# Three attention sweeps: the gate projection's matmuls are issued behind the transposes of the preceding unit

## The chip, the cores and the metric

The kernel runs on one core of one Trainium2 chip. The metric is the device time of that core in microseconds (us), lower is better. A core has engines that each run their own instruction stream in order and meet only at semaphores: TensorE (PE in the profile, its weight loads PEld), VectorE (DVE), ScalarE (ACT), GpSimd (POOL), and SyncE (SP), which here starts most of the DMA transfers.

## The reference

Two layers of a decoder trunk over 512 tokens of width 1024. In each layer a normalised and modulated copy h of the residual stream is projected by one wide matrix. Its columns feed four token mixers side by side (a gated linear recurrence, multi-head latent attention MLA, differential attention, sliding-window attention SWA) and 4096 gate logits. The branch outputs are multiplied by the sigmoid of the gates, summed and projected; a mixture of 16 experts follows.

```python
def causal_probs(q_blk, k, q_start, scale):
    s = jnp.einsum('bqhd,bkhd->bhqk', q_blk, k).astype(jnp.float32) * scale
    ...
    return jax.nn.softmax(s, axis=-1)

def diff_mixer(...):
    ...
        p1 = causal_probs(q_blk[:, :, :, 0], k1, start, scale)
        p2 = causal_probs(q_blk[:, :, :, 1], k2, start, scale)
        return jnp.einsum('bhqk,bkhd->bqhd', (p1 - lam * p2).astype(v.dtype), v)
...
        branch = jnp.einsum('bsnw,nwd->bsnd', ys, w_branch[l])
        gate = jax.nn.sigmoid(gates.reshape(B, S, N_BRANCH, D))
        merged = jnp.sum(gate * branch, axis=2)
```

What matters here: the scores of a query tile, their row maximum, the exponential, for differential attention the weighted difference of two softmaxes, the transposed probabilities, and the product with the values. The gate logits `h W_gate` depend on none of that; they are plain matmul work that can be put anywhere in the layer.

## The kernel before

All work is float32. Each engine has its own Python function that writes out its whole instruction stream; all of them walk the same list `SCHEDULE` (line 162), which holds three steps `("sweep", MLA)`, `("sweep", DIFF)` and `("sweep", SWA)`. The stream of each engine is a fixed order; an engine that waits on a semaphore holds back everything behind it in its own stream.

A sweep goes over units. A unit is one head and one tile of 128 queries: MLA has 8 heads x 4 tiles = 32 units, DIFF 4 x 4 = 16, SWA 32. A unit of tile t covers t + 1 key blocks of 128 (SWA: at most two). On PE, `sweep` (line 964) runs in iteration n:

- `scores(s, n)` (line 915): waits until the score bank is free, then q k^T of unit n. DIFF writes two banks, 6 and 7, in every unit; MLA and SWA take bank 6 or 7 in turn.
- `gates(kind, n, units)` (line 751): this unit's share of the gate logits. One step is one matmul of 128 x 128 weights by 512 tokens (each float32 matmul is recorded as two MATMULs). `GATE_SLOTS` gives 32 steps to MLA (1 for a unit), 80 to DIFF (5 for a unit), 64 to SWA (2 for a unit).
- `turn_probs(s, n - 1)` (line 931): transposes the probabilities of the unit before. For MLA and SWA it waits for that unit's exponential (the score bank's `emptied`), for DIFF it waits for `probs_ready`.
- `values(s, n - 2)` (line 946): probabilities times values of the unit two before, from the copy that ACT made of the transposes.

On DVE, `sweep` (line 1838) runs `rowmax(s, n)` (line 1778: the mask is added, the negated row maximum is taken; twice for DIFF, once for each bank) and then, for DIFF, `combine(n - 1)` (line 1800: the two sums are inverted, the first probabilities scaled, the second subtracted; its last instruction gives `probs_ready`):

```python
                    if n < s.units:
                        rowmax(s, n)
                    if s.kind == "diff" and 1 <= n <= s.units:
                        combine(n - 1)
```

On ACT, `sweep` (line 1411) runs `exps(s, n)` (line 1398: the exponential of unit n, once `rowmax_ready` has come), then the copy of gate chunks that are full (line 1346), then the copy of the transposes of unit n - 1 (line 1419). POOL has no work inside a sweep. SP loads the gate weights into a ring of four slots and stores the gate logits to DRAM.

Ahead of the SWA sweep every engine but PE goes through `("dif_post", 0)`, the norm of the differential attention's output; PE has nothing there.

Of the kernel before, what the change touches and what calls it, by code (L numbers as in the profile page):

```python
# [171 lines left out]
def share(kind, n, units):  # L172

    steps = 2 * NC * GATE_SLOTS[kind]
    if kind == "hgrn":
        return tuple(min(steps, m // 3 * NC + (0, 3, 6)[m % 3]) for m in (n, n + 1))
    return steps * n // units, steps * (n + 1) // units
# [8 lines left out]
def build(nc, a, out, rate):  # L186

    with ExitStack() as ctx:
# [166 lines left out]
        def bank(b, n=512):  # L355
            return ps[:, b, 0:n]
# [4 lines left out]
        def tt(t):  # L361
            return slice(t * P, (t + 1) * P)
# [284 lines left out]
        def _(eng):  # L647
# [4 lines left out]
            def alone():  # L652

                eng.sem_inc(waited, 1)
# [5 lines left out]
            def later(sem):  # L660
                owed.append(sem)

            def free(b):

                eng.wait_ge(emptied[b], p.so_far(emptied[b]))
                eng.wait_ge(handed[b], p.so_far(handed[b]))

            def mm(o, lhsT, rhs, start=True, stop=True, last=False, transpose=False):

                if transpose:  # L670
                    ins = nc.tensor.transpose(o, lhsT, rhs)  # L671
                else:
                    ins = nc.tensor.matmul(o, lhsT, rhs, start=start, stop=stop)  # L673
                if owed and not last:
                    ins.then_inc(owed[0], p.gives(owed.pop(0)))
                return ins

            def turn(o, src, k=P, last=False):
                return mm(o, src, ident[0:k, 0:k], last=last, transpose=True)
# [6 lines left out]
            def slot():  # L686

                j = ring_at.next()
                eng.wait_ge(slot_loaded[j], p.so_far(slot_loaded[j]))
                return j  # L690

            def w3(j, n):
                return ring[:, j, 0:NC * n].rearrange("p (k n) -> p k n", k=NC)
# [57 lines left out]
            def gates(kind, n, units):  # L751

                banks = (3,) if kind == "hgrn" else (4, 5)
                lo, hi = share(kind, n, units)
                if lo == 0:
                    for b in banks:
                        free(b)
                        alone()
                for at in range(lo, hi):
                    c, k = divmod(at, NC)  # L760
                    b = banks[c % len(banks)]
                    if at % (2 * NC) == 0:
                        held["gate"] = slot()
                    if k == 0 and c >= len(banks):
                        eng.wait_ge(gates_copied, p.next(gates_copied))
                    w = w3(held["gate"], 256)
                    ins = mm(bank(b), w[:, k, tt(c % 2)], H[:, k], k == 0, k == NC - 1, last=k == NC - 1)
                    if k == NC - 1:
                        ins.then_inc(gates_done, p.gives(gates_done))
                        if c % 2:  # L770
                            later(slot_used[held["gate"]])
# [143 lines left out]
            def scores(s, n):  # L915
                t, h, kt = s.tile(n), s.head(n), s.blocks(n)
                keys = slice(kt[0] * P, (t + 1) * P)
                w = len(kt) * P
                if s.kind == "mla":
                    parts = [(mlaQ[0:QKD, h, tt(t)], mlaK[0:QKD, h, keys])]  # L920
                elif s.kind == "diff":
                    parts = [(difQ[r, h, tt(t)], difK[r, h, keys]) for r in (slice(0, HD), slice(HD, P))]
                else:
                    r = slice((h // 4) * HD, (h // 4 + 1) * HD)
                    parts = [(swaQ[r, h % 4, tt(t)], swaK[r, keys])]
                for b, (q, k) in zip(s.banks(n), parts):
                    free(b)
                    mm(bank(b, w), q, k, last=True).then_inc(filled[b], p.gives(filled[b]))
                    p.mark((handed if s.kind == "diff" else emptied)[b])

            def turn_probs(s, n):
                if s.kind == "diff":
                    eng.wait_ge(probs_ready, p.next(probs_ready))
                else:
                    eng.wait_ge(emptied[s.banks(n)[0]], p.so_far(emptied[s.banks(n)[0]]))
                b = 2 + n % 2
                free(b)
                kt = s.blocks(n)
                for i in range(len(kt)):
                    last = i == len(kt) - 1  # L940
                    ins = turn(ps[:, b, tt(i)], probs[n % 2][0][:, tt(i)], last=last)
                    if last:
                        ins.then_inc(filled[b], p.gives(filled[b]))
                        p.mark(emptied[b])

            def values(s, n):
                t, h, kt = s.tile(n), s.head(n), s.blocks(n)
                eng.wait_ge(emptied[2 + n % 2], p.so_far(emptied[2 + n % 2]))
                b = t % 2
                if s.first(n):  # L950
                    free(b)
                d = DV if s.kind == "diff" else HD
                for i, k in enumerate(kt):
                    v = {"mla": lambda: mlaV[:, k, h * d:(h + 1) * d],
                         "diff": lambda: DVt[:, k, h * d:(h + 1) * d],
                         "swa": lambda: SQKV[:, k, 640 + (h // 4) * d:640 + (h // 4 + 1) * d]}[s.kind]()
                    end = i == len(kt) - 1
                    last = end and s.last(n)
                    ins = mm(ps[:, b, h * d:(h + 1) * d], probsT[n % 2][:, i], v, i == 0, end, last=last)
                    if last:  # L960
                        ins.then_inc(filled[b], p.gives(filled[b]))
                        p.mark((handed if s.kind == "diff" else emptied)[b])

            def sweep(s):
                for n in range(s.units + 2):
                    if n < s.units:
                        scores(s, n)
                        gates(s.kind, n, s.units)
                    if 1 <= n <= s.units:
                        turn_probs(s, n - 1)  # L970
                    if n >= 2:
                        values(s, n - 2)
                eng.wait_ge(gates_copied, p.next(gates_copied, 2))
                alone()
# [14 lines left out]
            def do(step, i):  # L989
# [32 lines left out]
                elif step == "swa_turn":  # L1022
                    eng.wait_ge(gained, p.next(gained, 4))
                    for t in range(NT):
                        free(2)
                        for k in range(4):
                            last = k == 3
                            ins = turn(ps[:, 2, tt(k)], SQKV[:, t, tt(k)], last=last)
                            if last:
                                ins.then_inc(filled[2], p.gives(filled[2]))  # L1030
                                p.mark(emptied[2])
                        free(3)
                        turn(ps[:, 3, 0:P], SQKV[:, t, 512:640], last=True).then_inc(
                            filled[3], p.gives(filled[3]))
                        p.mark(emptied[3])
                elif step == "sweep":
                    sweep(i)
                elif step == "section":
                    section(4)
                elif step == "ada":  # L1040
                    ring_at.next(2)
                elif step == "dif_y":
                    later(sweeps_done)
                    y_turn(y_tok["diff"], 2)
                elif step == "swa_y":
                    y_turn(y_tok["swa"], 3)
# [1479 lines left out]
```

## Time and profile before

| | |
|---|---|
| median of 3 runs | 2851.31 us (2850.01 to 2853.7) |
| profiled execution: its own time | 2850.2 us |
| its span, first to last instruction | 2848.4 us |
| granted TensorE clock, mean share of full speed | 0.924 |
| PE busy | 2493.0 us, 88% of the span |
| DVE, ACT, POOL busy | 36%, 25%, 17% |

How to read it: busy times are of one profiled execution; its own time lies 1.8 us above its span and 1.1 us below the median of the runs. A row of the timeline gives start, duration, engine, line, operation, output<-inputs, shapes, count, and in brackets the idle time before and what ended it. Consecutive matmuls overlap in the record, so the pace of PE is read from start to start. The three sweeps of the first layer lie at 516 to 586 us (MLA), 654 to 752 us (DIFF) and 752 to 856 us (SWA); those of the second layer stand some 1406 us later.

### The profile page before, as it was taken

Reading aid. Unit: us, or ns where it says so; the run is one execution under the profiler, and the core shown is the slowest. Engines: PE = TensorE matmul, PEld = TensorE weight load, DVE = VectorE, ACT = ScalarE, POOL = GpSimd, SP = SyncE. Lnnn points to the kernel's source line nnn. Section 1 sums busy time; section 2 is a strip of 40 time slices with the busy share of each in tenths; the row PEclk is TensorE's granted clock in tenths of the full one; section 3 lists DMA queues with packets and bytes.
Section 4 is the critical chain, followed back from the end, with each engine's and each line's share of the span. In section 5 each row is a group of like instructions: output and inputs, shape, how many; then the busy total and the mean of one; then the engine's idle time right before and its main releaser. Section 6 shows DMA issues by size and latency. Waiting matters only on the chain.

```text
span 2848.4 us, 28347 instructions
## 1 busy us (share of the span) xinstructions
PE 2493.0 (88%) x10206; PEld 1670.0 (59%) x10206; DVE 1024.6 (36%) x2147; ACT 710.2 (25%) x1531; POOL 480.0 (17%) x465
## 2 busy tenths in 40 slices
PE   4899997999998886999768999979899987879996
PEld 2486675774453364776535866756744533667774
DVE  6306653443433323111163166433444343221113
ACT  2203322333332112111112133224323401211111
POOL 1003324010001130113100033330200022101230
PEclk7999998999999997999969999989999998979997
DMA  7122131231215633872161212221322253448502
GB/s 218 59 70 60 49 112 51 79 93 49 67 38 182 206 133 137 309 266 71 58 204 59 69 49 64 93 93 39 91 71 67 81 189 133 171 179 303 211 8 89
DMA packets 203432, 325.03 MB, mean 114 GB/s; under 512 B 32032, under 2 KB 165024, under 8 KB 187552
## 3 DMA queue, kind: packets, MB, share of 16 engines
q1 hardware_dynamic: 180656, 301.13, 31.4%
q0 software_dynamic: 19296, 19.98, 2.2%
q10 hardware_dynamic: 3344, 2.12, 0.2%
q8 instruction: 84, 1.38, 0.2%
q14 instruction: 52, 0.43, 0.1%
HBM read 348.28 MB, written 47.19 MB: 139 GB/s over the span
## 4 chain that ended last, share of the span: by engine, by line
PE 79%; DVE 9%; DMA 4%; issue 3%; ACT 2%; SPq 2%; POOL 1%; ACTq 0%; POOLq 0%; DVEq 0%
PE ps L673 74%; PE ps L671 5%; DVE spare L1657 2%; DMA ring<-in_ada_w 2%; SPq L499 1%; DVE ssq L1767 1%; DVE M_rounded L1644 1%; DMA M<-h_rows,find_i 1%; DVE X L2127 1%; DVE SC L1657 1%; DMA Y<-y_rows 0%; DMA ring<-in_w_in 0%; ACT Y L1396 0%; DMA bias_row<-in_router_bias 0%; DVE spare L1660 0%
## 5 line engine op out<-in xcount | busy, mean ns | idle before, releaser
L673 PE MATMUL ps<-H,ring 128*128 128x512 f32 x1280 | 620.9, 620 | 26.3 <-issue 21.1
L673 PE MATMUL ps<-ring,H 128*128 128x256 f32 (+1 forms) x1920 | 415.1, 379 | 15.7 <-DMA ring<-in_w_in 15.7
L673 PEld LDWEIGHTS ps<-H,ring 128*128 128x128 f32 x1280 | 235.2, 195 | 289.7 <-issue 271.4
L673 PEld LDWEIGHTS ps<-ring,H 128*128 128x128 f32 x1920 | 363.5, 193 | 66.4 <-DMA ring<-in_w_in 16.5
L673 PE MATMUL ps<-Y,ring 128*128 128x512 f32 x512 | 232.1, 613 | 50.1 <-DVE SC L2069 46.4
L673 PEld LDWEIGHTS ps<-Y,ring 128*128 128x128 f32 x512 | 99.7, 197 | 178.2 <-issue 174.7
L2422 POOL TENSOR_TENSOR Y<-M,Y 128x512 f32<-128x512 f32 x56 | 83.9, 1504 | 600.2 <-ACT Y L1534 554.8
L2241 DVE TENSOR_TENSOR SC<-SC,ps 128x256 f32<-128x256 f32 x46 | 19.4, 422 | 357.2 <-ACT SC L1606 357.2
L673 PE MATMUL ps<-Y,M 128*128 128x256 f32 x576 | 133.1, 388 | 14.0 <-ACT M L1598 11.8
L673 PE MATMUL ps<-ring,M 128*128 128x256 f32 x576 | 129.1, 381 | 7.1 <-ACT M L1598 6.5
L2440 POOL TENSOR_TENSOR M<-M,SC 128x512 f32<-128x512 f32 x48 | 60.4, 1264 | 433.9 <-DVE SC L2069 433.9
L1407 ACT ACTIVATE SC<-ps,nmax 128x256 f32<-128x256 f32 (+3 forms) x192 | 94.2, 492 | 154.1 <-DVE nmax L1792 154.1
L673 PEld LDWEIGHTS ps<-Y,M 128*128 128x128 f32 x576 | 109.7, 194 | 32.8 <-ACT M L1598 15.0
L673 PEld LDWEIGHTS ps<-ring,M 128*128 128x128 f32 x576 | 108.4, 190 | 23.3 <-ACT M L1598 8.3
L1657 DVE SCALAR_TENSOR_TENSOR spare<-ring,cact,spare 128x256 f32<-128x256 f32 x280 | 118.8, 498 | 0.0
L671 PEld LDWEIGHTS ps<-ident,SC 128*128 128x128 f32 (+1 forms) x452 | 62.5, 154 | 87.0 <-issue 73.0
L2358 POOL TENSOR_TENSOR DQK<-DQK,rows 128x512 f32<-128x512 f32 x24 | 30.5, 1270 | 475.4 <-DVE DQK L1769 474.8
L673 PEld LDWEIGHTS ps<-Y 64*128 64x128 f32 x896 | 86.4, 190 | 40.4 <-issue 27.3
L1789 DVE TENSOR_TENSOR ps<-ps,cmask 128x128 f32<-128x128 f32 x128 | 38.0, 296 | 186.0 <-PE ps L673 185.7
L1606 ACT ACTIVATE SC<-ps 128x256 f32<-128x256 f32 x46 | 17.6, 383 | 339.8 <-PE ps L673 339.8
L673 PE MATMUL ps<-Y 64*128 64x128 f32 x896 | 97.3, 288 | 4.2 <-POOL Y L2422 4.2
L671 PE MATMUL ps<-ident,SC 128*128 128x128 f32 (+1 forms) x452 | 84.7, 275 | 13.7 <-ACT SC L1407 11.4
(349 smaller groups left out, 3435.0 us busy)
## 6 DMA issues: line engine op xcount, KB each, us to landing
ring<-in_w_in SPq DMA_DIRECT2D x272, 256.0 KB, 4.2
ring<-in_ada_w SPq DMA_DIRECT2D x192, 256.0 KB, 5.0
ring<-in_w_branch SPq DMA_DIRECT2D x64, 256.0 KB, 4.8
Y<-in_moe_w_gate SPq DMA_DIRECT2D x16, 1024.0 KB, 6.4
ring<-in_moe_w_up SPq DMA_DIRECT2D x16, 1024.0 KB, 5.9
gate_logits<-CM SPq DMA_DIRECT2D x44, 256.0 KB, 2.4
DVt<-gate_logits SPq DMA_DIRECT2D x8, 1024.0 KB, 7.1
SQKV<-gate_logits SPq DMA_DIRECT2D x8, 1024.0 KB, 8.1
```

The costliest lines, as they stand in the source:

```text
L499: eng.dma_start(dst, src).then_inc(slot_loaded[j], p.gives(slot_loaded[j], 16))
L671: ins = nc.tensor.transpose(o, lhsT, rhs)
L673: ins = nc.tensor.matmul(o, lhsT, rhs, start=start, stop=stop)
L1407: act(probs[n % 2][i][:, 0:w], bank(b, w), ACT.Exp, bias=nmax[:, n % 2, i:i + 1], accum_out=total).then_inc((handed if s.kind == "diff" el ...
L1644: v.tensor_tensor(y, x, h.bitcast(F32), ALU.subtract).then_inc(act_ready, p.gives(act_ready))
L1657: ins = v.scalar_tensor_tensor(out=part[i], in0=w[i][:, k], scalar=cact[:, k:k + 1], in1=part[i], op0=ALU.mult, op1=ALU.add)
L1767: v.tensor_reduce(ssq[:, 0:n], tmp, AX, ALU.add).then_inc(sums_ready, p.gives(sums_ready))
L1789: v.tensor_tensor(ps[:, b, tt(t)], ps[:, b, tt(t)], cmask[:, :], ALU.add).then_inc(vector_step, p.gives(vector_step))
L2127: ins = v.scalar_tensor_tensor(out=X[:, c, tt(t)], in0=ps[:, 4 * (t % 2) + c // 4, tt(c % 4)], scalar=mod[:, 5 * NC + c:5 * NC + c + 1], i ...
L2358: ins = eng.tensor_tensor(x, x, g, ALU.mult)
L2422: eng.tensor_tensor(hgQs[i], hgQ[:, pr], hgE[i], ALU.mult).then_inc(qs_ready[i], p.gives(qs_ready[i]))
L2440: eng.tensor_tensor(m, m, SC[:, 4 + i], ALU.add).then_inc(added[i], p.gives(added[i]))
```

## The change

In PE's `sweep` the call of `gates` moves from directly behind `scores` to behind `turn_probs`. Nothing else is changed, on no engine.

```diff
                 for n in range(s.units + 2):
                     if n < s.units:
                         scores(s, n)
-                        gates(s.kind, n, s.units)
                     if 1 <= n <= s.units:
                         turn_probs(s, n - 1)
+                    if n < s.units:
+                        gates(s.kind, n, s.units)
                     if n >= 2:
                         values(s, n - 2)
```

## Rows read from the trace of the kernel before

**Rows 1.** The page: busy time of each engine, and the last chain by engine.
```profile
PE 2493.0 (88%) x10206; PEld 1670.0 (59%) x10206; DVE 1024.6 (36%) x2147; ACT 710.2 (25%) x1531; POOL 480.0 (17%) x465
...
PE 79%; DVE 9%; DMA 4%; issue 3%; ACT 2%; SPq 2%; POOL 1%; ACTq 0%; POOLq 0%; DVEq 0%
```

**Rows 2.** Windows over the three sweeps, layer 1: stretch, length, busy by engine, granted clock.
```profile
516.20:586.10 69.90, 69.90 (x357) 46.56 (x354) 27.76 (x70) 32.23 (x101) 0.00 (x0) 1.00 0.12 39
654.10:751.80 97.70, 97.23 (x345) 48.72 (x344) 44.59 (x131) 31.14 (x93) 0.00 (x0) 1.00 0.24 71
751.80:850.10 98.30, 92.59 (x330) 49.86 (x329) 37.52 (x108) 37.68 (x137) 5.05 (x4) 0.97 0.13 41
```

**Rows 3.** Timeline of one DIFF unit of tile 2: gates, mask, combine, transposes.
```profile
703.93 4.56 PE L673 MATMUL ps<-H,ring 128*128 128x512 f32 x10
704.03 0.30 DVE L1789 TENSOR_TENSOR ps<-ps,cmask 128x128 f32<-128x128 f32 x1 [3.14 <-PE ps L673]
...
705.63 0.16 DVE L1808 RECIPROCAL dr<-dl 128x2 f32<-128x2 f32 x1
...
706.48 0.62 DVE L1815 SCALAR_TENSOR_TENSOR SC<-SC,dr 128x384 f32<-128x384 f32 x1
...
708.32 0.49 PE L671 MATMUL ps<-ident,SC 128*128 128x128 f32 x3
```

**Rows 4.** Timeline, DIFF units of tiles 0, 1 and 3: gates' start, combine's last instruction.
```profile
664.43 4.56 PE L673 MATMUL ps<-H,ring 128*128 128x512 f32 x10
...
666.31 0.35 DVE L1815 SCALAR_TENSOR_TENSOR SC<-SC,dr 128x128 f32<-128x128 f32 x1
...
691.93 4.56 PE L673 MATMUL ps<-H,ring 128*128 128x512 f32 x10
...
694.14 0.48 DVE L1815 SCALAR_TENSOR_TENSOR SC<-SC,dr 128x256 f32<-128x256 f32 x1
...
743.70 4.56 PE L673 MATMUL ps<-H,ring 128*128 128x512 f32 x10
...
746.58 0.75 DVE L1815 SCALAR_TENSOR_TENSOR SC<-SC,dr 128x512 f32<-128x512 f32 x1
```

**Rows 5.** Timeline, MLA units of tile 0: gates, end of the exponential, next gates.
```profile
520.19 1.02 PE L673 MATMUL ps<-H,ring 128*128 128x512 f32 x2
...
521.32 0.19 ACT L1407 ACTIVATION_READ_ACCUMULATOR SC<-ps,nmax 128x1 f32 x1
...
521.61 1.02 PE L673 MATMUL ps<-H,ring 128*128 128x512 f32 x2
```

**Rows 6.** Timeline, SWA units of tile 2: gates, end of the exponential, next gates.
```profile
802.80 1.98 PE L673 MATMUL ps<-H,ring 128*128 128x512 f32 x4
...
804.58 0.19 ACT L1407 ACTIVATION_READ_ACCUMULATOR SC<-ps,nmax 128x1 f32 x1
...
805.95 1.99 PE L673 MATMUL ps<-H,ring 128*128 128x512 f32 x4
```

**Rows 7.** Timeline, start of the SWA sweep: second unit's gates, exponential, first transpose.
```profile
754.55 1.98 PE L673 MATMUL ps<-H,ring 128*128 128x512 f32 x4
...
762.00 0.19 ACT L1407 ACTIVATION_READ_ACCUMULATOR SC<-ps,nmax 128x1 f32 x1
...
762.24 0.47 PE L671 MATMUL ps<-ident,SC 128*128 128x128 f32 x1 [5.71 <-ACT SC L1407]
```

**Rows 8.** Windows over idle gaps of PE outside the sweeps and what followed them.
```profile
214.88:218.00 3.12, 0.01 (x1) 0.05 (x1) 0.70 (x2) 3.02 (x5) 0.00 (x0) 1.00 0.00 0
218.10:224.90 6.80, 6.80 (x24) 4.70 (x24) 4.89 (x6) 2.91 (x7) 2.80 (x2) 0.50 0.52 154
...
1071.47:1074.75 3.28, 0.01 (x2) 0.03 (x1) 1.82 (x4) 2.18 (x4) 0.00 (x0) 1.00 0.00 0
1074.95:1078.25 3.30, 3.30 (x5) 0.58 (x4) 3.30 (x6) 3.30 (x6) 0.00 (x0) 0.50 0.00 0
...
1291.48:1297.00 5.52, 2.49 (x16) 2.22 (x16) 1.38 (x2) 0.98 (x2) 3.03 (x3) 1.00 0.19 71
```

## The prediction

> **What bounds the kernel now.** I read the page first. PE is busy for 88% of the span and carries 79% of the chain that ended last [rows 1], so the question in any stretch is whether PE has a hole in it. The windows over the sweeps come next, because the change touches nothing outside them. In MLA, PE is busy for all of 69.90 us and in DIFF for 97.23 of 97.70 us, both at the full granted clock; in SWA it is busy for 92.59 of 98.30 us, and the 5.71 us that are missing are one gap at the sweep's start [rows 2, 7]. DVE and ACT are below half busy in all three. So the sweeps are bound by PE as it stands, PE has nothing left to win there by a new order, and moving instructions inside PE's stream can only keep the time or open holes. Whether it opens them is read from the timeline: what has PE's transposes to wait for, and what work stands ahead of them.
>
> **What moves.** No instruction is added or removed, no transfer and no semaphore. Before, PE's order is scores(n), gates(n), turn(n - 1), values(n - 2); after, scores(n), turn(n - 1), gates(n), values(n - 2). The gate matmuls no longer lie between a unit's scores and the transposes of the unit before. They now lie between those transposes and the values, where no row shows a wait to be covered. Queued behind turn(n - 1) when it waits are gates(n), values(n - 2) and scores(n + 1), so a late turn delays all of PE. SP's and POOL's queues are not passed: SP loads gate weights and stores logits by semaphores that come a little later, and in DIFF the units get longer, so both gain slack. ACT copies full gate chunks one iteration later than their matmuls, so that wait keeps its cover too. I take these at nothing.
>
> **DIFF: the stall.** This is the main term. In DVE's stream rowmax(n) stands ahead of combine(n - 1), and rowmax(n) needs scores(n). The timeline of a tile-2 unit shows it: the gates start at 703.93, which is where the scores end for PE; the mask starts at 704.03, the first instruction of combine only at 705.63, and its last ends at 706.48 + 0.62 = 707.10, which is 3.17 us behind the scores [rows 3]. DVE had idled 3.14 us ahead of that mask, waiting for these scores, so the chain isn't late for another reason. Now it is hidden: PE runs gates until the transposes start at 708.32, 4.39 us after the scores, 1.2 us later than they need. After the change nothing stands between, and PE waits.
>
> The same reading for the other tiles, from the gates' start to the end of combine: tile 0, 664.43 to 666.66, 2.23 us; tile 1, 691.93 to 694.62, 2.69 us; tile 3, 743.70 to 747.33, 3.63 us [rows 4]. From the release to the first transpose I add 0.1 us, since a transpose that waited for ACT started 0.05 us after its release, at 762.24 against 762.19 [rows 7], and its weight load is no longer hidden. Sixteen units stall except in the first iteration, which has no turn; the turn of the last unit comes behind the last gates as before and keeps its cover. So 15 stalls in a layer: 3 x 2.33 + 4 x 2.79 + 4 x 3.27 + 4 x 3.73 = 46.2 us. In the first unit of tiles 1 to 3, combine still works on the narrower unit, which takes some tenths off; I take 46 us, and 92 us for two layers. Nothing takes these back: scores(n + 1) needs the exponential of n, which in this order is done during gates(n), and everything behind the sweep waits for PE.
>
> **DIFF: the clock.** The stalls are long enough to matter to TensorE's clock. In the trace a gap of 3.12 us at the full clock was followed by 6.80 us at half (granted 0.50 of full speed, the 1.2 GHz level), one of 3.28 us by 3.30 us at half, and one of 2.45 us by no fall: that whole stretch shows 1.00 [rows 8]. The stall of tile 0 lies below the gap without a fall, those of tiles 1 to 3 from between the two to well above. I count a fall behind each of the 12 stalls of tiles 1 to 3 and none behind the 3 of tile 0, 24 falls in two layers. A fall costs half the PE time that lies in it: 3.30 x 0.5 = 1.65 us for the short one, 6.80 x 0.5 = 3.4 us for the long one. Behind each stall stand ten wide MATMULs, and the short fall is filled by wide ones too (5 in 3.30 us, against 24 in the 6.80 us of the long one) [rows 3, 8], so I stay near the lower price: 2.1 us, 24 x 2.1 = 50 us. The bounds are 0 (no fall) and 30 x 3.4 = 102 us.
>
> The Trainium skill, "TensorE: Matmul & The Clock Gate", section "HAM oscillation — how this bites in real kernels", describes a kernel in which a wait behind every burst of matmuls put each next burst back at half rate. By that rule every stall is followed by a fall, which would make this term 30 x 2.1 = 63 us and the time 13 us longer, still inside the forecast's own range below; rows 8 agree for two of the three gaps.
>
> **MLA.** Turn(n - 1) waits for the exponential. From the gates' start the exponential of a tile-0 unit ends after 521.51 - 520.19 = 1.32 us, and the next scores end after 521.61 - 520.19 = 1.42 us [rows 5]; without gates in between, the transposes are released about as PE arrives. Later tiles have more PE work in a unit. I take 2 us for both layers, for the first unit, whose gates are not behind it yet, and for tenths in tile 0; bounds 0 and 5 us (0.15 us in each of 32 units of the first two tiles).
>
> **SWA.** In steady state the exponential ends 804.77 - 802.80 = 1.97 us after the scores, and the next scores end after 3.15 us [rows 6]: covered by 1.2 us, cost 0. At the sweep's start it is different. PE now runs the gates of the second unit, 1.98 us, while DVE and ACT are still in the norm of DIFF's output, and then idles until 762.24 [rows 7]. After the change these gates stand behind that wait, so the 1.98 us are added; 3.96 us if all of it falls under the half clock. I take 2 us, 4 us for two layers.
>
> **Sum.** 92 + 50 + 2 + 4 = 148 us. The profiled execution took 2850.2 us, 1.1 us below the median of the runs; against the median the forecast is 2851.3 + 148 = 2999 us, 5.2% slower. Its own range is 2976 to 3025 us: stalls between 88 and 96 us, the clock between 40 and 70 us.
>
> **Rivals.** *The clock stays up.* The gaps of rows 8 stand in other stages; here dense matmuls lie on both sides of every stall. Then 92 + 2 + 4 = 98 us, 2949 us. Against it: the gaps of 3.12 and 3.28 us fell. Chance 0.14, with partial forms up to 2976 us.
>
> *The clock falls long behind every stall.* A long fall reaches into the next stall's surroundings, and all 30 pay 3.4 us: 92 + 102 + 8 = 202 us, 3053 us. Against it: the stretch most like the gates recovered in 3.30 us. Chance 0.12.
>
> *The stall doesn't come about, since combine(n - 1) runs ahead of rowmax(n).* What it needs, the exponential of n - 1, is done before scores(n), and DVE idles 3.14 us there [rows 3]. If DVE took whichever is ready first, the turn would find its input waiting, DIFF would cost nothing, and MLA and SWA alone would leave 2851 + 6 = 2857 us; at the lower bounds of these two terms, 0 and no added gates, 2851 us, not slower. The point that decides is whether the first instruction of combine starts ahead of the scores' end. Against it: it starts 1.60 us after the mask, in the written order. Chance 0.02.
>
> *The change doesn't do what it says:* PE issues the gate matmuls past the waiting turn, and the time stays at 2851 us. For it: weight loads are recorded ahead of the matmuls in front of them. Against it: at 762.24 PE stood idle for 5.71 us behind one waiting transpose, with scores and gates of the next unit queued behind it [rows 7]. Chance 0.02. The same page of the Trainium skill, section "Step-by-step: what each phase is for", says that only weight loads are pulled ahead and that matmuls keep program order, which speaks against this rival too.
>
> **How the numbers follow.** The forecast has 0.69, the remaining 0.01 goes to something unseen that makes it faster. The range should hold the forecast and most of the rival with the clock up, and the lower part of the long falls: 2947 to 3035 us. A measurement of this kernel can tell about 0.2%, 5.7 us, from no change. Slower by more than that: 0.69 + 0.14 + 0.12 = 0.95. Within it: the two rivals without a stall, 0.04. Faster: 0.01.
>
> **What would show it right or wrong.** In DIFF of the changed kernel each turn should show an idle time of PE released by DVE line 1815, 2.3 us in tile 0 rising to 3.7 us in tile 3, 15 in a layer; the first layer's DIFF sweep should grow from 97.7 to about 169 us, with a granted clock well below 1.00. MLA and steady SWA should keep their length within 1 us, and the gap at the SWA sweep's start should grow by 2 us to 7.7. DIFF at its old length, or a stall released by ACT, would make the stall term wrong; DIFF some 144 us long at clock 1.00 would make the clock term wrong.

## The result and the profile after

The changed kernel takes 2980.3 us (median of 4 runs, 2978.0 to 2983.3) against 2850.7 us for the kernel before: 1.0455 times its time, 95% interval 1.0437 to 1.0473, slower by 129.6 us. The forecast was 2999 us in a range of 2947 to 3035 us.

The page of the changed kernel, against [rows 1]: busy by engine, the last chain by engine, and the group of the transposes, whose idle time now stands at its end.

```profile
PE 2528.1 (85%) x10206; PEld 1687.2 (57%) x10206; DVE 1025.8 (34%) x2147; ACT 706.3 (24%) x1531; POOL 480.1 (16%) x465
...
PE 77%; DVE 11%; issue 4%; DMA 4%; ACT 2%; SPq 2%; POOL 1%; ACTq 0%; POOLq 0%; DVEq 0%
...
L671 PE MATMUL ps<-ident,SC 128*128 128x128 f32 (+1 forms) x452 | 95.4, 301 | 105.5 <-DVE SC L1816 87.7
```

The instruction counts are the same. (Lines behind the edit have moved by one: combine's last instruction is line 1816 here, 1815 before.) PE waits 87.7 us for that one line, which released nothing that PE waited for before. PE is busy 35 us longer with the same number of instructions; the windows below show the slower clock behind it.

The windows over MLA, DIFF of layer 1, and DIFF of layer 2, against [rows 2], and below them the windows on one stall (idle, behind it, later):

```profile
513.50:585.50 72.00, 71.87 (x370) 48.51 (x369) 27.80 (x70) 33.83 (x103) 0.00 (x0) 1.00 0.12 41
651.70:816.00 164.30, 120.45 (x346) 58.82 (x345) 44.60 (x131) 31.19 (x93) 0.00 (x0) 0.84 0.15 43
...
2122.70:2285.70 163.00, 119.14 (x346) 57.99 (x345) 44.61 (x131) 31.17 (x93) 0.00 (x0) 0.85 0.15 43
...
731.85:735.00 3.15, 0.01 (x1) 0.01 (x1) 2.89 (x8) 1.24 (x4) 0.00 (x0) 0.88 0.00 0
735.00:740.90 5.90, 5.90 (x10) 2.81 (x11) 0.00 (x0) 0.49 (x1) 0.00 (x0) 0.50 0.00 0
741.20:744.00 2.80, 2.80 (x12) 1.28 (x10) 0.69 (x1) 0.00 (x0) 0.00 (x0) 1.00 0.00 0
```

DIFF grew from 97.7 to 164.3 us in the first layer and to 163.0 us in the second, by 66.6 and 65.3 us, and its granted clock fell from 1.00 to 0.84 and 0.85. Both layers of DIFF together carry 132 us, all of the loss. MLA's window holds some matmuls of its neighbours; from its first scores to the start of its last transpose it took 70.0 us instead of 69.5, in each layer.

The timeline of the unit around that stall, weight loads left out, against [rows 3]:

```profile
730.93 0.92 PE L673 MATMUL ps<-M 64*128 64x384 f32 x4
731.88 0.30 DVE L1790 TENSOR_TENSOR ps<-ps,cmask 128x128 f32<-128x128 f32 x1 [7.64 <-PE ps L673]
...
733.48 0.15 DVE L1809 RECIPROCAL dr<-dl 128x2 f32<-128x2 f32 x1
...
734.32 0.62 DVE L1816 SCALAR_TENSOR_TENSOR SC<-SC,dr 128x384 f32<-128x384 f32 x1
734.99 0.90 PE L671 MATMUL ps<-ident,SC 128*128 128x128 f32 x3 [3.15 <-DVE SC L1816]
735.69 7.14 PE L673 MATMUL ps<-H,ring 128*128 128x512 f32 x10
```

The reader is to see the same chain on DVE as before (mask, two maxima, combine: 3.06 us from 731.88 to 734.94), now with nothing of PE beside it. The transposes start 0.05 us behind the release, after 3.15 us of idle time, and the gates, 4.56 us before, take 7.14 us: the granted clock stands at 0.50 from the stall's end to 740.9. In the stall's own row it is 0.88, so it fell before the stall ended.

The list of PE's waits in DIFF of layer 1 counts them:

```profile
PE ps L671 <- DVE SC L1816: 43.9, 15, 3.6
```

In SWA the gap at the start grew as the rows below show, but steady units became shorter. From the timeline of PE: the start, against [rows 7], and the gates of two units in a row, against [rows 6].

```profile
826.41 0.48 PE L671 MATMUL ps<-ident,SC 128*128 128x128 f32 x1 [7.62 <-ACT SC L1408]
...
910.97 1.88 PE L673 MATMUL ps<-H,ring 128*128 128x512 f32 x4
...
914.07 1.88 PE L673 MATMUL ps<-H,ring 128*128 128x512 f32 x4
```

From the first scores of SWA to the first matmul of the merge behind it, layer 1, before (first line) and after:

```profile
751.80:863.20 111.40, 104.02 (x393) 57.51 (x393) 40.61 (x117) 45.05 (x155) 5.05 (x4) 0.97 0.15 48
...
816.00:926.70 110.70, 101.42 (x393) 56.91 (x393) 40.68 (x117) 42.97 (x155) 5.05 (x4) 0.97 0.15 47
```

### The profile page after: what moved, and what is told of

It reads as the page before. It is cut to its first block, busy times and chain, and to the rows that moved or that the text cites. A ratio compares the mean times of both kernels' runs of the same rounds, so it can differ in the third digit from the quotient of the medians.

```text
span 2976.3 us, 28347 instructions
## 1 busy us (share of the span) xinstructions
PE 2528.1 (85%) x10206; PEld 1687.2 (57%) x10206; DVE 1025.8 (34%) x2147; ACT 706.3 (24%) x1531; POOL 480.1 (16%) x465
## 4 chain that ended last, share of the span: by engine, by line
PE 77%; DVE 11%; issue 4%; DMA 4%; ACT 2%; SPq 2%; POOL 1%; ACTq 0%; POOLq 0%; DVEq 0%
PE ps L673 71%; PE ps L671 6%; DVE spare L1658 2%; DMA ring<-in_ada_w 2%; SPq L499 1%; DVE ssq L1768 1%; DVE nmax L1793 1%; DVE M_rounded L1645 1%; DMA M<-h_rows,find_i 1%; DVE X L2128 1%; DVE SC L1658 1%; DVE SC L1816 1%; DVE ps L1790 1%; DMA Y<-y_rows 0%; DMA ring<-in_w_in 0%
## 5 line engine op out<-in xcount | busy, mean ns | idle before, releaser
L673 PE MATMUL ps<-H,ring 128*128 128x512 f32 x1280 | 646.5, 643 | 25.3 <-issue 21.1
L673 PEld LDWEIGHTS ps<-H,ring 128*128 128x128 f32 x1280 | 248.7, 209 | 266.4 <-issue 256.2
L671 PE MATMUL ps<-ident,SC 128*128 128x128 f32 (+1 forms) x452 | 95.4, 301 | 105.5 <-DVE SC L1816 87.7
```

## The experiments

Times are medians; ratios are to the kernel before, measured on the same chip, with 95% intervals. "Layer 1" lengths of DIFF run from its first scores to the first scores of SWA. Each edit moves the lines behind it: combine's last instruction is line 1816, 1819 or 1820 in the waits below. In the diffs, `...` marks what is left out.

**1. DIFF keeps the old order, MLA and SWA take the new one.**

```diff
+                        if s.kind == "diff":
+                            gates(s.kind, n, s.units)
                     if 1 <= n <= s.units:
                         turn_probs(s, n - 1)
-                    if n < s.units:
+                    if n < s.units and not (s.kind == "diff"):
                         gates(s.kind, n, s.units)
```

> The new order in MLA and SWA only; DIFF keeps the gates directly behind the scores. Theory (all of the loss is DIFF's uncovered combine): the DIFF sweep back at 97.7 us, the whole within 5 us of the kernel before, 2848 to 2856 us. Rival (MLA's turn, short of cover by tenths in each of 32 units, and SWA's start carry part of it): over 2860 us, with idle time ahead of MLA's turns.

Measured: 2848.0 us, ratio 0.9998 (0.9989 to 1.0007). DIFF's window:

```profile
651.50:749.30 97.80, 97.33 (x347) 48.79 (x345) 44.61 (x131) 31.17 (x93) 0.00 (x0) 1.00 0.25 71
```

The new order costs nothing that can be measured in MLA and SWA. The rival is out. (MLA's 0.5 us in a layer is there in this trace too.) The gap at SWA's start is there at its full 7.63 us, so something gives its 2 us back: SWA's steady units take 3.10 us here too.

**2. Only DIFF takes the new order** (the condition of the run before, turned round).

> The other half of the split: the new order in DIFF only, MLA and SWA as before. Theory: the whole loss is here, 2975 to 2986 us, as long as the changed kernel; the gap at SWA's start back at 5.7 us. Rival (the parts add up otherwise, the longer gap at SWA's start costs its 2 us in each layer): 4 to 6 us below the changed kernel.

Measured: 2981.0 us, ratio 1.0462 (1.0441 to 1.0484), with DIFF at 163.2 us in layer 1, the gap at SWA's start at 5.72 us and SWA's units at 3.15 us. DIFF's window:

```profile
653.50:816.70 163.20, 119.34 (x345) 57.81 (x344) 44.60 (x131) 31.19 (x93) 0.00 (x0) 0.85 0.15 43
```

The whole loss is DIFF's.

**3. Combine ahead of the row maximum on DVE**, PE's new order kept.

```diff
-                    if n < s.units:
-                        rowmax(s, n)
                     if s.kind == "diff" and 1 <= n <= s.units:
                         combine(n - 1)
+                    if n < s.units:
+                        rowmax(s, n)
```

> The changed order of PE in all sweeps, and on DVE combine(n - 1) ahead of rowmax(n) in DIFF. Theory (the turn waits because its probabilities stand behind the next unit's row maximum in DVE's stream): no turn of DIFF waits more than 0.3 us, the clock stays at 1.00 in DIFF, the whole at 2848 to 2858 us. Rival (the turn behind the scores is late by itself, by the exponential or by the weight load): DIFF keeps stalls of over 1 us per unit and the whole stays above 2900 us.

Measured: 2856.7 us, ratio 1.0022 (1.0013 to 1.0031); DIFF 100.9 us at clock 1.00. Twelve of the 15 stalls of a layer are gone, and some 123 of the 129.6 us with them. But three stalls of 1.3 us are left, where the theory expected none above 0.3 us. PE's waits in DIFF, and the timeline around one of them:

```profile
PE ps L671 <- DVE SC L1816: 3.9, 3, 1.3
...
688.94 0.69 DVE L1825 COPY DQK<-ps 128x512 f32<-128x512 f32 x1 [3.47 <-PE ps L673]
689.55 0.15 DVE L1809 RECIPROCAL dr<-dl 128x2 f32<-128x2 f32 x1
...
690.32 0.48 DVE L1816 SCALAR_TENSOR_TENSOR SC<-SC,dr 128x256 f32<-128x256 f32 x1
...
690.86 0.44 PE L671 MATMUL ps<-ident,SC 128*128 128x128 f32 x2 [1.32 <-DVE SC L1816]
```

At the end of each tile DVE first copies the finished tile out (`tile_out`). That copy needs the tile's last values, which PE now issues behind the gates, and combine stands behind it: DVE waited 3.47 us for it while combine stood in the queue. That this is the cause is tested next.

**4. The same, with `tile_out` of DIFF one iteration later.**

```diff
+                late = 3 if s.kind == "diff" else 2
-                for n in range(s.units + 2):
+                for n in range(s.units + late):
...
-                    if n >= 2 and s.last(n - 2):
-                        tile_out(s, s.tile(n - 2))
+                    if n >= late and s.last(n - late):
+                        tile_out(s, s.tile(n - late))
```

> As with combine ahead of the row maximum, and DIFF's copy of a finished tile (tile_out) one iteration later in DVE's stream. Theory (the three stalls of 1.3 us that were left in each layer come from combine standing behind that copy, which waits for values that PE now issues behind the gates): they go, DIFF at 97 to 98 us, the whole 2847 to 2853 us. Rival (they come from elsewhere): DIFF stays near 101 us, the whole at 2855 to 2859 us.

Measured: 2845.6 us, ratio 0.9989 (0.9978 to 1.0000). DIFF takes 96.7 us in both layers, and no turn waits:

```profile
657.60:754.40 96.80, 96.61 (x346) 48.74 (x345) 45.79 (x131) 29.63 (x93) 0.00 (x0) 1.00 0.25 72
```

So the new order of PE is not slow by itself. It is slow together with DVE's order, and with DVE's order mended DIFF is even 1.0 us shorter than before. The whole landed 1.4 us below the expected range; the interval of its ratio just reaches 1.0000, so it can't be told from the kernel before.

**5. Two of DIFF's five gate steps ahead of the turn, three behind it.**

```diff
-            def gates(kind, n, units):
+            def gates(kind, n, units, first=0, count=99):
...
+                lo, hi = lo + first, min(hi, lo + first + count)
...
+                    ahead = 2 if s.kind == "diff" else 0
                     if n < s.units:
                         scores(s, n)
+                        gates(s.kind, n, s.units, 0, ahead)
                     if 1 <= n <= s.units:
                         turn_probs(s, n - 1)
                     if n < s.units:
-                        gates(s.kind, n, s.units)
+                        gates(s.kind, n, s.units, ahead)
```

> The changed kernel, but in DIFF two of the five gate steps stay ahead of the turn (1.72 us of cover) and three go behind it. Theory: each stall shrinks by 1.72 us, to 0.5 us in tile 0 and 1.9 us in tile 3, 18 us in a layer; gaps this short bring no fall of the clock in DIFF; the whole 2851 + 36 + 1 = 2888 us, 2880 to 2896. Rival (the clock's price follows from the order of work and not from the length of the gap): falls remain, some 20 us in a layer, 2915 to 2935 us.

Measured: 2885.4 us, ratio 1.0121 (1.0104 to 1.0137). DIFF's window and PE's waits in it:

```profile
653.20:768.60 115.40, 100.26 (x345) 47.53 (x344) 44.60 (x131) 31.14 (x93) 0.00 (x0) 1.00 0.21 61
...
PE ps L671 <- DVE SC L1819: 15.1, 15, 1.7
```

Each stall became shorter by 1.9 us, a little more than the 1.72 us of cover, and the clock never fell in DIFF. Behind 15 gaps of 0.3 to 1.7 us in this layer the granted clock stayed at 1.00.

**6. Useless matmuls in the stalls**, in DIFF, into the bank that the transposes overwrite.

```diff
             def turn_probs(s, n, filler=0):
+                if filler:
+                    free(2 + n % 2)
+                    for _ in range(filler):
+                        mm(bank(2 + n % 2), ident[:, :], H[:, 0], last=True)
...
-                        turn_probs(s, n - 1)
+                        turn_probs(s, n - 1, (2, 3, 3, 4)[s.tile(n)] if s.kind == "diff" and n < s.units else 0)
```

> The changed kernel, with matmuls of no use (128x128 by 512, into the bank that the transposes overwrite) between scores and turn in DIFF: 2, 3, 3, 4 steps in tiles 0 to 3, 1.72 to 3.44 us, shorter than each stall, so that the turn starts as before. Theory (two terms, 88 us of waiting and some 45 us of half clock): the granted clock stays at 1.00 in DIFF, the sweep takes 97.7 + 44 = 142 us instead of 164, the whole 2934 to 2944 us. Rival (the half clock costs nothing, the time is all waiting): 2975 to 2985 us as without them, or more.

Measured: 2934.3 us, ratio 1.0300 (1.0284 to 1.0316). DIFF's window, and PE's waits for combine in it:

```profile
652.10:793.40 141.30, 139.08 (x438) 65.10 (x437) 44.62 (x131) 31.19 (x93) 0.00 (x0) 1.00 0.17 50
...
PE ps L671 <- DVE SC L1820: 2.2, 7, 0.4
```

This takes the two terms apart. The turns start as late as in the changed kernel, but PE is kept busy until at most 0.4 us before them, and the clock stays at 1.00. DIFF takes 141.3 us instead of 164.3, the whole 46.0 us less than the changed kernel. That is the clock; the 43.6 us by which DIFF is still longer than before is the waiting. In DIFF of this layer PE runs 92 matmul instructions more than in the changed kernel (438 against 346), and the kernel is faster for it.

**7. One gate step ahead of the turn** (`ahead = 1` in the edit of experiment 5).

> As with two steps ahead of the turn in DIFF, but with one (0.86 us of cover). From the two ends measured, a stall is the changed kernel's less 0.95 us for a step: 1.3 us in tile 0 to 2.7 us in tile 3. Theory (waiting goes down by the cover, the clock's price comes only with the long gaps): waiting 30 us in a layer; tiles 0 to 2 without falls, tile 3 with some, 0 to 8 us in a layer; the whole 2850 + 60 + 0 to 16 = 2910 to 2926 us. Rival (each gap costs clock in proportion to its length): some 30 us of clock, 2938 to 2945 us.

Measured: 2928.6 us, ratio 1.0277 (1.0250 to 1.0303): 2.6 us above the theory's range and 9 below the rival's, so neither held as written. DIFF's window, PE's waits in it, and one gap with what followed it:

```profile
652.70:792.20 139.50, 111.48 (x346) 52.29 (x345) 44.60 (x131) 31.13 (x93) 0.00 (x0) 0.91 0.18 50
...
PE ps L671 <- DVE SC L1819: 28.0, 15, 2.6
...
709.00:710.89 1.89, 0.01 (x1) 0.01 (x1) 1.69 (x6) 1.20 (x5) 0.00 (x0) 1.00 0.19 65
711.40:714.60 3.20, 3.20 (x5) 1.21 (x4) 0.00 (x0) 0.35 (x2) 0.00 (x0) 0.50 0.22 82
```

The waiting was near what was expected (28.0 us for 30). The falls were not: I had them in tile 3 alone, and they came behind gaps from 1.89 us up, in 7 of 8 of this layer, four of them in tile 2, while the seven of 1.16 to 1.63 us brought none. DIFF is 41.8 us longer than before, 28.0 us of that waiting, and (1 - 0.91) x 139.5 = 12.6 us of full-speed time was not granted.

**8. A use of the finding: gates where a wait is.** In the kernel before, PE idles 5.71 us at SWA's start [rows 7]. The old order is kept and SWA's 64 gate steps are dealt out so that the first unit gets 9.

```diff
 def share(kind, n, units):
     steps = 2 * NC * GATE_SLOTS[kind]
+    if kind == "swa":
+        return tuple(m and 9 + 55 * (m - 1) // 31 for m in (n, n + 1))
```

> The kernel before, with SWA's 64 gate steps dealt out otherwise: 9 in the first unit, where PE waits for the norm of DIFF's output, and 1 or 2 in the other 31. Theory (gate matmuls are worth what they cover): the 5.7 us gap at SWA's start is filled in both layers and its fall of the clock goes, 2849 - 11 to 2849 - 16 us, 2833 to 2838 us; later units need no more than one step of cover. Rival (units with one step no longer cover the exponential): idle time ahead of the turns in steady SWA, the gain lost, 2845 to 2855 us.

Measured: 2835.3 us, ratio 0.9952 (0.9938 to 0.9966). The gap shrinks to 0.57 us in layer 1 and the clock doesn't fall. A repetition beside the next variant:

> The run with 9 steps in SWA's first unit and the old order once more, on the same chip as its variant: 2832 to 2838 us.

Measured: 2836.0 us, ratio 0.9961 (0.9947 to 0.9975).

**9. SWA in the new order, 11 gate steps in its first unit, MLA and DIFF in the old order.**

> MLA and DIFF as in the kernel before, SWA in the changed order, with 11 of its 64 gate steps in the first unit and 1 or 2 in the other 31. Theory (in steady SWA the new order saves 0.05 us per unit, 3.15 to 3.10 us, and only the start of the sweep lost by it): the start's gap filled and the saving kept, 1 to 3 us below the run with 9 steps in the old order, 2831 to 2835 us. Rival (with one step behind the turn the exponential is no longer covered): idle time ahead of SWA's turns, 2836 us or more.

Measured: 2828.9 us, ratio 0.9932 (0.9917 to 0.9947). The SWA stage took 101.6 us against 103.8 us in the repetition of experiment 8 (and 111.4 us before); its window:

```profile
749.50:851.10 101.60, 99.81 (x393) 56.35 (x392) 40.72 (x117) 42.96 (x155) 5.08 (x4) 1.00 0.16 52
```

That is a version faster than both kernels, by a little more than expected (2831 to 2835 us). No turn of the sweep waits, so one step of gates behind the turn is enough cover in steady SWA.

**10. All that helped, together:** MLA old; DIFF and SWA in the new order; experiments 3 and 4 on DVE; 11 steps in SWA's first unit.

> What the runs showed to help, together: MLA in the old order; DIFF and SWA in the changed order; in DVE's stream combine ahead of the row maximum and DIFF's tile_out one iteration later; 11 of SWA's gate steps in its first unit. Theory (the savings add up: DIFF 1 us shorter in each layer, SWA 10 us): 2 us below the run with SWA alone, 2825 to 2829 us, and no turn of any sweep waits. Rival (they hinder each other at the border of the two sweeps, where the late copy of the last tile delays the norm of DIFF's output): above 2831 us.

Measured: 2828.6 us, ratio 0.9928 (0.9914 to 0.9941). DIFF is 1.0 us shorter here too (96.7 us in layer 1), but the whole can't be told from experiment 9; whether the savings add up stays open.

## Why the prediction was right, and where it missed

**That DIFF is the place, and combine the cause: right, and shown.** With DIFF alone in the new order the loss is whole (experiment 2), without it there is none (1). The wait goes when combine moves ahead of the row maximum (3, 4), and it shrinks with the gate steps left ahead of the turn (5, 7). All of it was legible in [rows 3]: DVE's second step of the unit starts after the first has had its scores.

**The stall: right, a little too long.** 92 us were forecast, 87.7 us measured. The stalls of a layer ran from 2.22 us in tile 0 over 2.68 and 3.15 to 3.62 us in tile 3, each some 0.11 us below the forecast. Half of that is the release, which took 0.05 us in the unit shown and not 0.1; the other half is that the idle time of the profile starts where the last scores' matmul ends, and I had counted from the start of the instruction behind them. The first stalls of tiles 1 to 3 took 2.48, 2.95 and 3.41 us, 0.2 us less again; the forecast had this, but allowed 0.2 us for all three.

**The clock: right in kind, 50 us forecast, about 45 us measured** (DIFF with and without filler: 164.3 - 141.3 = 23.0 us, and 21.7 us in layer 2; by the medians of the whole 46.0). Two errors stand in it. "None behind the 3 of tile 0" was wrong: in each layer two of those three stalls were followed by a fall, and of the 24 longer ones three were not. I count 25 falls in the two layers against 24 forecast; that the counts agree so well is luck. And one fall cost 45 / 25 = 1.8 us and not 2.1. That the single gap of 2.45 us without a fall [rows 8] marked a safe length was the weak link: experiment 7 shows falls from 1.89 us up. The trace of the kernel before had a counterexample that [rows 8] leave out, a gap of 2.08 us with half clock in most of what followed, though the work there is of another kind:

```profile
358.67:360.75 2.08, 0.00 (x0) 0.00 (x0) 1.87 (x3) 1.18 (x3) 1.83 (x2) 1.00 1.02 237
360.75:368.00 7.25, 5.95 (x33) 5.69 (x33) 1.54 (x3) 0.00 (x0) 1.17 (x1) 0.55 0.36 109
```

**SWA: the step that failed.** I wrote that PE has nothing left to win by a new order, and that steady SWA costs 0. The start did lose what was forecast, 7.62 - 5.71 = 1.91 us in a layer. But the steady units went from 3.15 us [rows 6] to 914.07 - 910.97 = 3.10 us, which gives back about 0.05 x 31 = 1.6 us, more than the 1 us within which steady SWA was to stay. In the first layer the half clock behind the gap was shorter too, 3.39 us of work instead of 5.26 us, here before (first line) and after, which gives back 0.9 us more:

```profile
762.24:767.50 5.26, 5.26 (x10) 2.63 (x10) 0.75 (x4) 1.55 (x8) 0.00 (x0) 0.50 0.00 0
...
826.41:829.80 3.39, 3.39 (x5) 1.28 (x5) 0.00 (x1) 0.81 (x4) 0.00 (x0) 0.50 0.00 0
```

So the sweep and what follows it up to the merge took 110.7 us instead of 111.4; in the second layer, where the half clock was only about 0.6 us shorter, the length hardly changed (111.35 against 111.42 us). A busy PE is not a PE at a fixed pace: with the new order its pace changed, and a window that shows PE busy throughout can't tell this. (DIFF too had something to win: 1.0 us in a layer once nothing waits, experiment 4.) With MLA's 2 us, of which 0.9 us came, the 6 us forecast for the two sweeps are none that can be measured (experiment 1: -0.6 us, within some 3 us either way).

**The sums.** Two don't come out of the prediction's own terms. The rival with long falls adds 8 us where MLA and SWA have 2 + 4 = 6. And with stalls of 88 to 96, a clock term of 40 to 70 and these 6 us, the forecast's own range would be 2985 to 3023 us, not 2976 to 3025. The measured 2980.3 us lies in the range as written, but 5 us below what those terms allow, as SWA and MLA brought nothing.

**The rivals.** "The clock stays up" is out: the filler run shows what that kernel would have taken, 2934 us. "Long falls behind every stall" is out: five of the 30 stalls had no fall, and 21 of the 25 falls were shorter than one unit's gates at full clock (4.56 us). Combine did not run ahead in the kernel as it was, and PE did not pass a waiting transpose: in the unit shown the gates start 0.70 us behind the transposes.

**What is left.** Of the 18 us between 148 and 129.6 us, 4 us are the stalls, some 5 the clock and 6 MLA and SWA. The other 3 us are less than the variation of stretches that no edit touches: the first MLA sweep starts between 513.4 and 519.5 us in the 13 traces, with the same instructions ahead of it in all of them.

## What to carry to other kernels

Independent matmul work is worth what it covers. Before moving it, write down for each wait on the path what stands in front of it on every engine that feeds it. Here the decisive item was the order of two steps in another engine's stream, and moving that one too made the new order harmless. In this kernel stalls of 2.2 to 3.6 us on TensorE cost their length and about half as much again in clock (87.7 and about 45 us); stalls of up to 1.7 us cost their length alone. Where PE waits anyway, as at the start of a sweep, is the place for such work: dealing the same gate steps out there made the kernel 0.4 to 0.5% faster, and 0.7% with SWA in the new order as well.

## What the runs showed of the hardware

PE's pace in SWA differed with the order of the same work. Gates, then transposes, then values, then scores took 3.15 us in a unit; transposes, gates, values, scores 3.10 us, with the same instructions, no wait on either side, and the clock at 1.00 in both. In the new order the values start 1.72 us behind the gates' start; in the old one the transposes started 1.82 us behind it, and the gates of the new order start 0.05 us later behind the transposes than the values did before. The cause of the difference stays open.

In DIFF, with dense matmuls on both sides, the granted clock fell to 0.50 (the 1.2 GHz level) behind idle gaps of PE as short as 1.89 us, and behind none of 15 gaps of 0.3 to 1.7 us. In the changed kernel not every gap was followed by a fall, though they were 2.2 us and more: 25 of 30 were.

The Trainium skill, "TensorE: Matmul & The Clock Gate", section "HAM oscillation — how this bites in real kernels", describes a matmul kernel in which waits of about 3 to 5 us put every next burst at half rate. Where the prediction counts a fall behind all 30 stalls by it, it leaves out how long those waits were: by its own forecast 7 of the 15 stalls of a layer are shorter than 3 us. In this case shorter waits did it too, though not each time: of the 15 gaps of DIFF in the first layer, 13 of 2.22 to 3.62 us were followed by a fall in the changed kernel, 7 of 1.89 to 2.56 us in experiment 7, and none in experiment 5.
